# Three of four chunks of the last adaLN modulation, from TensorE to VectorE

## What was changed

TensorE keeps one chunk of modulation 5 (`HERE` 4 to 1), and VectorE's `ada_add` sums 15 chunks instead of 12. The three additional chunks, two passes each (one per token set), are at the end of VectorE's conv units 21, 22 and 23, into `early_up`, which lies in `res` where the sums and the chunk of modulation 3 lay. The first pass of each sum at the out units reads `early_up` and writes `added_up`. For that, the partition sums of modulation 3 come at conv unit 20 instead of 21, with what follows them, and x comes back from DRAM in two transfers: the first 2 of 6 parts where all came before, the other 4 once `early_up` has been read.

```diff
--- before.py
+++ after.py
@@ -59,20 +59,24 @@
 
 
 STREAM = [2, 4, 5]
-HERE = 4
-EVENT_SETS = [[(m, k) for k in range(first, min(first + 2, KC + 1))] for m in STREAM for first in range(0, KC + 1 if m < N_MOD - 1 else HERE, 2)]
+HERE = 1
+EVENT_SETS = [[(m, k) for k in range(first, min(first + 2, KC + 1 if m < N_MOD - 1 else HERE))]
+              for m in STREAM for first in range(0, KC + 1 if m < N_MOD - 1 else HERE, 2)]
 SETS_Q = [(14, 2)]
 SETS_KV = [(1, 3), (3, 2)]
-SETS_CONV = {s: 3 + n for n, s in enumerate([0, 1, 3, 4, 6, 7, 9, 10, 12, 13, 15, 16, 17, 18, 19, 21, 23])}
+SETS_CONV = {s: 3 + n for n, s in enumerate([0, 1, 3, 4, 6, 7, 9, 10, 12, 13, 15, 16, 17, 18, 19, 21])}
 
 
 ORDER = [2, 4, 3, 5]
 CONV_ADDS = [1, 2, 3, 4, 5, 7, 8, 9, 10, 11, 13, 14, 15, 16, 17, 19]
-CONV_SUMS = 21
+CONV_SUMS = 20
 X_PARTS = 6
 X_PART = KC * T // X_PARTS
 ADDED = range(HERE, KC)
-ADDS_AT = {s: 2 for s in (3, 4, 5, 7, 8, 9, 10, 11, 12, 13)} | {2: 1, 14: 3}
+EARLY_ADDS = {21: 2, 22: 2, 23: 2}
+EARLY = 6
+X_EARLY, X_LATE_AT = 2, 30
+ADDS_AT = {s: 2 for s in (2, 4, 5, 7, 8, 9, 10, 11, 12, 13)} | {3: 1, 14: 3}
 ADA_USES = 2 * KC + HERE + 1
 
 
@@ -247,6 +251,7 @@
         ada_buf = [ring[:, 7, 0:D], ring[:, 7, D:2 * D]]
         added_up = [ring[:, 6, 0:D], ring[:, 6, D:2 * D]]
         added_up_3 = [res[:, 0:D], res[:, D:2 * D]]
+        early_up = [res[:, D:2 * D], res[:, 2 * D:3 * D]]
         chunk_3 = res[:, 2 * D:3 * D]
         x_copy = nc.dram_tensor("x_copy", (X_PARTS, P, X_PART), F32).ap()
 
@@ -519,8 +524,11 @@
                     perm_move(4)
                 if s - 4 == CONV_SUMS + 1:
                     sp.wait_ge(summed_3, 1)
-                    sp.dma_start(res[:, :].rearrange("p (n t) -> p n t", n=X_PARTS), x_copy.rearrange("n p t -> p n t")).then_inc(x_back, 16)
+                    sp.dma_start(res[:, 0:X_EARLY * X_PART].rearrange("p (n t) -> p n t", n=X_EARLY), x_copy[0:X_EARLY].rearrange("n p t -> p n t")).then_inc(x_back, 16)
                     perm_move(3)
+                if s == X_LATE_AT:
+                    sp.wait_ge(add_done, EARLY + 2)
+                    sp.dma_start(res[:, X_EARLY * X_PART:].rearrange("p (n t) -> p n t", t=X_PART), x_copy[X_EARLY:].rearrange("n p t -> p n t")).then_inc(x_back, 16)
 
 
 
@@ -1617,6 +1625,28 @@
                         v.wait_ge(add_done_3, 2 * k + n - 1)
                         stt(added_up_3[n], chunk_3, cond[:, k, n:n + 1], added_up_3[n], ALU.mult, ALU.add).then_inc(add_done_3, 1)
 
+            adds = [0]
+
+            def ada_add(count):
+                for i in range(adds[0], adds[0] + count):
+                    k, n = ADDED[i // 2], i % 2
+                    t = 2 * KC + k
+                    rows, sums = ada_buf[t % 2], added_up[n]
+                    v.wait_ge(ada_landed[t % 2], 16 * (t // 2 + 1))
+                    if i < 2:
+                        ts(early_up[n], rows, cond[:, k, n:n + 1], None, ALU.mult).then_inc(add_done, 1)
+                    elif i < EARLY:
+                        v.wait_ge(add_done, i - 1)
+                        stt(early_up[n], rows, cond[:, k, n:n + 1], early_up[n], ALU.mult, ALU.add).then_inc(add_done, 1)
+                    elif i < EARLY + 2:
+                        v.wait_ge(unit_used, U_QKV + U_CONV)
+                        v.wait_ge(add_done, i - 1)
+                        stt(sums, rows, cond[:, k, n:n + 1], early_up[n], ALU.mult, ALU.add).then_inc(add_done, 1)
+                    else:
+                        v.wait_ge(add_done, i - 1)
+                        stt(sums, rows, cond[:, k, n:n + 1], sums, ALU.mult, ALU.add).then_inc(add_done, 1)
+                adds[0] += count
+
             for n in range(U_QKV - U_Q):
                 lo_part(U_Q + n + 1)
                 prep(n)
@@ -1746,6 +1776,7 @@
                         mix_lo(k)
                 if s in CONV_ADDS:
                     chunk_add(CONV_ADDS.index(s))
+                ada_add(EARLY_ADDS.get(s, 0))
             lo_part(U_QKV + U_CONV + 1)
             v.wait_ge(sums_done, 3)
             invert_root(ssum[1], bank[4][:, 0:T], D_CONV)
@@ -1763,6 +1794,8 @@
             v.wait_ge(x_back, 16)
 
             def x1_chunk(c):
+                if (c + 1) * T > X_EARLY * X_PART:
+                    v.wait_ge(x_back, 32)
                 if c % 2 == 0:
                     v.wait_ge(out_acc, c // 2 + 1)
                 else:
@@ -1798,21 +1831,6 @@
                     ch.link(nc.vector.tensor_reduce(shift_sum[:, n, :], shift_prod.rearrange("p (k e) -> p e k", k=KC), AX_X, ALU.add))
                 copy(shift_sum[:, 2, :], shift_sum[:, 1, :]).then_inc(router_ready, 1)
 
-
-            adds = [0]
-
-            def ada_add(count):
-                for i in range(adds[0], adds[0] + count):
-                    k, n = ADDED[i // 2], i % 2
-                    t = 2 * KC + k
-                    v.wait_ge(ada_landed[t % 2], 16 * (t // 2 + 1))
-                    if i < 2:
-                        v.wait_ge(unit_used, U_QKV + U_CONV)
-                        ts(added_up[n], ada_buf[t % 2], cond[:, k, n:n + 1], None, ALU.mult).then_inc(add_done, 1)
-                    else:
-                        v.wait_ge(add_done, i - 1)
-                        stt(added_up[n], ada_buf[t % 2], cond[:, k, n:n + 1], added_up[n], ALU.mult, ALU.add).then_inc(add_done, 1)
-                adds[0] += count
 
             for s in range(1, U_OUT + 1):
                 if s == U_OUT:
```

## The program it belongs to

```python
sh1, sc1, g1, sh2, sc2, g2 = split(silu(cond) @ w_ada + b_ada, 6)   # w_ada: 2048 x (6*2048)
h = rms_norm(x, g_norm1) * (1 + sc1) + sh1
q, k, v, bg, cg, u = split(h @ w_in)
attn = block_attention(q, k, v)              # 8 query heads, 2 kv heads
conv_out = bg * short_conv(cg * u, conv_w)   # width 3
mixed = concat(rms_norm(attn), rms_norm(conv_out))
x = x + g1 * (mixed @ w_out)
h2 = rms_norm(x, g_norm2) * (1 + sc2) + sh2
x = x + g2 * ec_moe(h2, ...)                 # 16 experts, top tokens per expert
```

## The kernel as it stood

| | before |
|---|---|
| time, median of 3 runs | 1523.64 us (1523.54 to 1525.57) |
| the profiled execution: time / span | 1525.6 us / 1523.9 us |
| TensorE matmul busy | 1447.1 us (95%) |
| VectorE busy | 602.1 us (40%) |
| ScalarE busy | 254.9 us (17%) |
| granted TensorE clock, mean | 0.991 |
| HBM read over the span | 565.02 MB, 375 GB/s |
| VectorE busy, 400 to 420 / 420 to 440 / 440 to 460 us | 15.99 / 13.49 / 13.54 us |
| VectorE busy, 480 to 500 / 520 to 540 / 540 to 560 us | 18.73 / 19.15 / 19.14 us |

### Profiler output for the unedited kernel

One profiled execution on the slowest core, in us unless ns is written; L12 is line 12 of the kernel. 1 busy time (PEld: TensorE's weight loads), 2 busy tenths in 40 slices (PEclk: granted clock), 3 DMA queues, 4 the chain that ended last, 5 costly groups with the idle time before them and its releaser, 6 DMA issues.

```text
span 1523.9 us, 18531 instructions
## 1 busy us (share of the span) xinstructions
PE 1447.1 (95%) x7846; PEld 880.9 (58%) x7846; DVE 602.1 (40%) x1019; ACT 254.9 (17%) x358; POOL 26.8 (2%) x58
## 2 busy tenths in 40 slices
PE   6999999999999999999989999999889889899998
PEld 3667788888889997435435335335335335335433
DVE  5434977878768986101301301301301301211313
ACT  4223223333234223000000000000000000000200
POOL 0000000000000000000000000000000000000000
PEclk8999999999999999999999999999999999999999
DMA  9999688777787659999999999999999999999999
GB/s 373 403 395 341 259 330 305 276 260 258 279 292 269 222 188 375 368 434 432 429 433 429 433 432 431 432 431 433 432 431 433 431 432 433 430 432 428 430 423 351
DMA packets 99263, 572.48 MB, mean 376 GB/s; under 512 B 9532, under 2 KB 54532, under 8 KB 76676
## 3 DMA queue, kind: packets, MB, share of 16 engines
q1 hardware_dynamic: 87824, 520.14, 83.7%
q0 software_dynamic: 6912, 50.33, 8.6%
q10 hardware_dynamic: 4468, 1.14, 0.3%
HBM read 565.02 MB, written 6.55 MB: 375 GB/s over the span
## 4 chain that ended last, share of the span: by engine, by line
PE 66%; DMA 25%; DVE 5%; SPq 2%; issue 2%; ACT 0%; DVEq 0%
PE psum L639 64%; DMA ring<-in_w_up 20%; DMA ring<-in_w_ada 3%; SPq L551 2%; DMA res<-in_w_ada 1%; DVE res L1618 1%; DMA ring<-in_w_down 1%; DVE w_parts L1508 1%; PE psum L649 0%; PE psum L825 0%; PE psum L1077 0%; DVE stat L1578 0%; DVE hid L1577 0%; PE psum L1047 0%; DVE mix L1580 0%
## 5 line engine op out<-in xcount | busy, mean ns | idle before, releaser
L639 PE MATMUL psum<-ring,hid 128*64 128x512 f32 x3024 | 681.0, 598 | 52.9 <-DMA ring<-in_w_up 39.7
L639 PEld LDWEIGHTS psum<-ring,hid 128*64 128x64 f32 x3024 | 241.0, 138 | 469.5 <-issue 414.1
L1944 DVE TENSOR_TENSOR hid<-psum,hid 128x512 f32<-128x512 f32 x16 | 11.1, 692 | 517.1 <-PE psum L639 517.1
L639 PE MATMUL psum<-h_parts,w_parts 128*128 128x384 f32 x1152 | 207.3, 337 | 1.7 <-DVE mix L1651 1.7
L639 PEld LDWEIGHTS psum<-h_parts,w_parts 128*128 128x128 f32 x1152 | 199.9, 188 | 5.5 <-issue 2.5
L1508 DVE TENSOR_TENSOR w_parts<-ring,w_parts 128x2048 fp32r<-128x2048 f32 x52 | 119.0, 2289 | 76.0 <-ACT w_parts L1208 75.8
L1208 ACT ACTIVATE w_parts<-ring 128x2048 fp32r<-128x2048 f32 x52 | 99.6, 1915 | 210.4 <-PE psum L639 180.8
L639 PE MATMUL psum<-w_parts,h_parts 128*128 128x512 f32 x432 | 103.6, 395 | 1.3 <-DVE h_parts L1552 1.3
L639 PE MATMUL psum<-ring,early 128*32 128x512 f32 (+4 forms) x694 | 98.1, 545 | 7.0 <-DMA ring<-in_w_ada 6.0
L639 PEld LDWEIGHTS psum<-w_parts,h_parts 128*128 128x128 f32 x432 | 79.6, 188 | 26.6 <-issue 10.3
L639 PEld LDWEIGHTS psum<-early,mix 128*128 128x128 f32 x768 | 86.6, 192 | 9.0 <-issue 9.0
(11 more groups left out here) (216 smaller groups left out, 748.9 us busy)
## 6 DMA issues: line engine op xcount, KB each, us to landing
ring<-in_w_up SPq DMA_DIRECT2D x30, 4096.0 KB, 23.2
ring<-in_w_gate SPq DMA_DIRECT2D x28, 4096.0 KB, 29.8
ring<-in_w_down SPq DMA_DIRECT2D x26, 4096.0 KB, 30.0
ring<-in_w_ada POOLq DMA_DIRECT2D x48, 1024.0 KB, 7.0
ring<-in_w_in SPq DMA_DIRECT2D x36, 1024.0 KB, 8.1
ring<-in_w_ada SPq DMA_DIRECT2D x28, 768.0 KB, 15.5
res<-in_w_ada SPq DMA_DIRECT2D x16, 1024.0 KB, 6.4
ring<-in_w_out SPq DMA_DIRECT2D x16, 1024.0 KB, 5.6
```

The costliest lines, as they stand in the source:

```text
L639: return nc.tensor.matmul(out, lhsT, rhs, start=start, stop=stop, skip_group_check=True)
L1944: tt(by_row, bank[1][:, :].rearrange("p (b a) -> p a b", a=4), by_row, ALU.mult).then_inc(act_ready, 1)
```

## Measured

Run time stayed within half a per cent, up by 0.2%.

| | before | after |
|---|---|---|
| time, median | 1524.21 us (16 runs) | 1527.52 us (16 runs, 1526.16 to 1532.31) |
| the profiled execution: time / span | 1525.6 / 1523.9 us | 1526.82 / 1525.1 us |
| TensorE matmul busy | 1447.1 us | 1446.3 us |
| VectorE busy | 602.1 us | 615.8 us |

The kernel is slower: 1.002 times the time of before, 95% interval 1.0013 to 1.0027, which is 2.0 to 4.1 us. The forecast was 1525.2 us, range 1521.0 to 1528.2; whether the kernel is slower by over 0.2%, to which the forecast gave a chance of 0.24, the interval leaves open. The forecast was added up from the 1523.64 us of the first three runs, and the median of 16 runs lies 0.57 us above that.

A forecast was written before the change was run, and what follows sets the result against it. The prediction took TensorE to bound the kernel around the change, with the expert weight stream behind it gated by this stage's end. Sum: 1523.6 - 2.8 + 4.4 = 1525.2 us, range 1521.0 to 1528.2 us.

The forecast's parts named there:

- TensorE sets the pace, and what it gains or loses here reaches the end almost whole: Around the change TensorE runs unbroken from 440.84 us for 150.61 us to the routing; gains or losses there reach the end.
- Three events less are 2.8 us: End of the conv units: three of four TensorE chunks removed; two took 1.85 us, so three save 2.8 us.
- The pair of unit 22 about fills the 4.87 us of idle time, and VectorE is 1 to 1.5 us late behind it: VectorE, conv unit 22: 4.7 us pair fills 4.87 us idle before 442.38 us; unit 21 passes and later sums add lateness.
- The pair of unit 23 moves the last conv chunk, and TensorE waits some 4.5 us at the sum of squares: Conv unit 23: only 1.59 us idle; chunk moves some 4 us, squares end about 457 us; TensorE nets 1.6 us lost.
- If VectorE finds slack, 1520.9 us: Strongest opposite case: enough VectorE slack before the last conv chunk, no TensorE wait, 1520.9 us; within 0.2%, no separate chance.

## Review

### Why the prediction was right in direction and short in size

The main cause of the slowdown (1527.5 against 1524.2 us) is the pair of VectorE passes at the end of conv unit 23. VectorE works in program order, and the pair (4.6 us) stands ahead of the last conv chunk, behind which are the last three attention parts and the sum of squares that TensorE needs in its first out unit. TensorE waits 3.01 + 0.75 us there. With this pair alone cut to 64 of 2048 columns, and all else left, the time was 1524.1 us and the four stages from the conv units to the first gather of the experts were 4.02 us shorter; with the pair done twice it was 1532.9 us. The 4.02 us are the pair's price behind the passes of units 21 and 22: these had put VectorE some 1.4 us back, and used up room that the pair would have had. No run has the pair of unit 23 alone at full width.

Point by point:

- "TensorE sets the pace, and what it gains or loses here reaches the end almost whole": it held. The time from the first gather to the end was 922.3 to 923.2 us in all seven traces (before, after and five variants), whether the gather came 1.3 us sooner or 8.3 later than in the kernel before, counted from one mark in the conv units.
- "Three events less are 2.8 us": the conv units got 2.52 us shorter. The events themselves were worth the 2.80 us forecast; the moves (sums of modulation 3 one unit sooner, x back in two parts) took 0.28 us back, as the kernel with the moves alone shows: 186.80 us in the conv units, against 184.00 in the changed kernel and 186.52 before.
- "The pair of unit 22 about fills the 4.87 us of idle time, and VectorE is 1 to 1.5 us late behind it": it held. VectorE started the pair of unit 23 0.04 us after TensorE's first attention matmul, and 1.35 us before it with all early passes narrow, so it was some 1.4 us late. With the pair of unit 23 narrow this lateness cost nothing (making the passes of units 21 and 22 narrow as well moved no stage by more than 0.02 us); with that pair at full width there was no room left, and the 1.4 us are part of TensorE's waits. With two chunks moved in place of three, no pass in unit 23 and no event behind unit 20, VectorE was late enough by itself for a wait of 0.69 us. The first of the three pairs is cheap besides, 2.48 us against 4.60 (a plain scaling of one tensor against a multiply-add of two). The Trainium skill, "VectorE: DVE Perf Modes", section "Mode 2×_2P — use both read ports for one tensor", says that a float32 operation with a single tensor source can give two results per cycle where one with two tensors gives one; these rows agree.
- "The pair of unit 23 moves the last conv chunk, and TensorE waits some 4.5 us at the sum of squares": the size was near (4.22 us in the first two out units), the place was not. 3.01 us were lost earlier in that half chunk, at the attention parts 5 to 7, which VectorE makes behind the same chunk, and only 0.75 us at the squares. VectorE makes the squares behind those parts, so the end of the squares set the total, and what TensorE had lost at the parts it no longer waited at the squares.
- What the forecast had wrong is its sum: it took 2.8 from the time and gave 4.4 back. Measured by stages, 2.52 came off and 4.22 + 0.60 + 0.38 = 5.20 went on, +2.7 us (the medians say +3.3, with 2.0 to 4.1 in the interval). The mis-sized term is the loss: it held no price for the conv parts behind the squares. TensorE caught up with VectorE a second time there, 0.60 us, in the changed kernel, and 0.59 or 0.60 with the last pair narrow, with all passes narrow, and with two chunks moved in place of three. Another 0.57 us of what the forecast lacked is no step of its argument: it started from a median of three runs, 1523.64 us, where 16 runs gave 1524.21.
- "If VectorE finds slack, 1520.9 us": no run came there, not even with VectorE's early passes all but gone. With all of them made narrow the time was 1522.8 us, 0.998 to 1.0 times before, and the trace shows 1.33 us of gain, not 2.8. The two events that had stood between unit 23 and the out units gave VectorE 1.85 us for its own chain from the last conv chunk to the conv parts (21.5 us). Before, TensorE got to the squares 1.9 us after VectorE had them (455.22 against 453.3 us), and 1.85 us less leave nothing over. With the events back on TensorE and only the moves left, the four out units took what they had before (17.40 and 16.64 us).

Two things stay open. The 0.38 us behind the out units shows in three of the four kernels with one chunk left on TensorE, but not in the one with the pair doubled. The rows place 0.35 us of it in the routing, at VectorE's first search for the largest values, which starts that much later behind TensorE's transposes (before, then after; in brackets the idle time and what ended it):

```profile
595.00 0.42 DVE L1873 MAX8 hid<-psum 64x8 f32<-64x256 f32 x1 [0.28 <-PE psum L966]
```

```profile
596.00 0.43 DVE L1891 MAX8 hid<-psum 64x8 f32<-64x256 f32 x1 [0.63 <-PE psum L974]
```

Why it starts later in these kernels no row shows. And the kernel with one pair made narrow timed about as the one of before (0.9987 to 1.0005), where its trace shows 1.34 us of gain; the interval holds both.

### What to carry to other kernels

An engine that is two thirds busy in a stretch, as VectorE was here (13.5 of 20 us), has room only where its holes are: before putting work into its order, find the idle time directly ahead of the next instruction that another engine waits for, and compare it with the length of the work, and with the lateness that work placed further ahead brings along: here 4.6 us put into a hole of 4.87 us, with 2.5 us one unit earlier, cost nothing by themselves, but left 1.4 us less room for the next pair. And work of the busy engine that seems to be pure cost may be what covers another engine's chain; when it is taken away, the gain ends where that chain shows, so follow the chain to its last link, not only to its first wait.

### What was not expected of the hardware

After standing still for 7.79 us (the pair of unit 23 doubled) TensorE came back at half its clock, 0.50 granted, the 1.2 GHz level, up to some 464 us; the waits of 3.01 and 0.75 us in the changed kernel left it at full clock:

```profile
452.00:456.00 4.00, 2.73 (x12) 2.15 (x13) 3.35 (x6) 0.53 (x1) 0.23 (x1) 1.00 0.99 424
456.00:460.00 4.00, 4.00 (x25) 4.00 (x24) 3.41 (x3) 0.53 (x1) 0.00 (x0) 1.00 0.72 250
```

So a wait can cost more than its length. The first two out units took 28.20 us with the pair doubled and 21.62 in the changed kernel, 6.6 us more; TensorE stood still only 4.0 us more of that (7.79 against 3.01 + 0.75), so some 2.5 us are matmuls at the lower clock, by this estimate. The stages behind them got 0.9 us shorter.

The same in-order mechanism may be part of why the runs of one kernel differ by 2 us and more; that isn't shown, as each kernel has one trace. In the profiled execution of before, TensorE stood still in conv unit 6, where the one of after did not; their timelines of TensorE, before first:

```profile
249.06 4.46 PE L639 MATMUL psum<-h_parts,w_parts 128*128 128x384 f32 x24 [1.68 <-DVE mix L1651]
```

```profile
243.28 8.57 PE L647 MATMUL psum<-h_parts,w_parts 128*128 128x384 f32 x48
```

and of VectorE:

```profile
218.37 4.61 DVE L1618 SCALAR_TENSOR_TENSOR res<-res,early 128x2048 f32<-128x2048 f32 x2 [2.02 <-DMA res<-in_w_ada]
...
231.88 4.61 DVE L1618 SCALAR_TENSOR_TENSOR res<-res,early 128x2048 f32<-128x2048 f32 x2 [4.33 <-issue]
```

```profile
216.87 4.62 DVE L1626 SCALAR_TENSOR_TENSOR res<-res,early 128x2048 f32<-128x2048 f32 x2 [0.47 <-DMA res<-in_w_ada]
...
226.80 4.62 DVE L1626 SCALAR_TENSOR_TENSOR res<-res,early 128x2048 f32<-128x2048 f32 x2 [0.66 <-DVE hid L1664]
```

VectorE waits in its order for a chunk of modulation 3, 2.02 us where it was 0.47, is late for the next adds (231.88 against 226.80 us, with 4.33 us of idle time ahead of them for which the rows name no releaser) and at last for a conv chunk that TensorE needs. Of seven traces five have that wait of TensorE at this place, 1.39 to 2.15 us long; the changed kernel and the one with two chunks have none. What the engines do up to there is the same in all seven, so it is hardly an effect of the change, but it moves a single profiled execution by nearly as much as the change does. Stages between two marks can be compared where spans can't.
